# Store of the memory keys behind the seventh attention step, the gate's mix of extra tokens on VectorE, and 22 products of a constant ahead of the first weights

### Which function is being tuned?

```python
def memory_kv(mem, g, w, kg):                      # keys of the 256 memory tokens, normalised by head
    kv = rms_norm(mem, g) @ w
    mk, mv = jnp.split(kv, 2, axis=-1)
    mk = rms_norm(mk.reshape(n, m, X_HEADS, HEAD_DIM), kg)
    return mk, mv.reshape(n, m, X_HEADS, HEAD_DIM)     # both are outputs, too

def chunk_spatial_gate(u, vn, w_s, b_s):           # second layer: u * (tril(W) vn + b)
    w = jnp.tril(w_s[:, :L, :L])
    mixed = jnp.einsum('gij,ncjgd->ncigd', w, vc) + b_s[:, :L].T[None, None, :, :, None]
    return u * mixed.reshape(n, t, B_WIDTH)

# each layer: x += [mixer(h), memory_attention(h)] @ W_out;  x += conv_ffn(x)
# layer 0: mixer = attention in a window of 128 (12 heads);  layer 1: mixer = chunk_spatial_gate
```

### Which lines change?

Three things are changed.

1. `mul` of the memory keys of layer 0 (their second half) goes from step 0 to step 4, and their store, with ScalarE's wait for them, from step 0 to before step 6. That of layer 1 stays where it was, as a step of its own.
2. The 6 extra tokens of the gate are mixed on VectorE: a product with broadcast weights (216 columns), a reduction, an addition of the bias, right behind the normalisation of `vg`. Six transposes and six matmuls of TensorE, two copies of VectorE and four small additions go. GpSimd lays out the weights with 12 copies and a mask, some hundred microseconds earlier, and their DMA becomes a broadcast to all partitions.
3. TensorE starts with 22 products of the constant `ones` into the bank of the sums, as soon as `ones` is set.

```diff
@@ schedule()
                 s.append(("half_mul", ("mk", 1)))
                 use("mk", 1)
+                s.append(("store_mk", 1))
...
-            then = [("v_turn",), ("sum", ("mk", 0)), ("root", ("mk", 0)), ("half_mul", ("mk", 0)), ("mul", ("mk", 0))]
+            then = [("v_turn",), ("sum", ("mk", 0)), ("root", ("mk", 0)), ("half_mul", ("mk", 0))]
+        if i == 4:
+            then = [("mul", ("mk", 0))]
+        if i == 6:
+            s.append(("store_mk", 0))
@@ sync: loads
-                            ("ws_t", ws_t), ("ws_e", ws_e), ("bb", bb)):
+                            ("ws_t", ws_t), ("bb", bb)):
                 sp.dma_start(t[:], d[name]).then_inc(late_landed, 16)
+            sp.dma_start(ws_e[:].rearrange("p j g i -> p (j g i)"),
+                         d["ws_e"].rearrange("j g i -> (j g i)").partition_broadcast(P)).then_inc(late_landed, 16)
@@ gpsimd
-            pool.affine_select(out=ws_e[:, :, :], in_=ws_e[:, :, :], compare_op=ALU.is_ge, fill=0.0, base=0,
-                               pattern=[[0, 4], [1, 6]], channel_multiplier=-1).then_inc(masked, 1)
-            pool.wait_ge(masked, 2)
+            for half in range(2):
+                lanes = slice(64 * half, 64 * half + 64)
+                for t in range(6):
+                    pool.tensor_copy(w_ext[lanes, t].rearrange("p i j -> p j i"), ws_e[lanes, :, (2 * t + half) // 3, :]) \
+                        .then_inc(w_ext_laid, 1)
+            pool.wait_ge(w_ext_laid, 12)
+            pool.affine_select(out=w_ext[:, :, :, :], in_=w_ext[:, :, :, :], compare_op=ALU.is_ge, fill=0.0, base=0,
+                               pattern=[[0, 6], [1, 6], [-1, 6]], channel_multiplier=0).then_inc(masked, 1)
@@ tensor
+            pe.wait_ge(zeroed, 1)
+            for _ in range(22):
+                pe.matmul(ps[:, B_STAT, 0:P], ones[:, :], ones[:, :], start=True, stop=True)
...
@@ tensor gate_turn(), gate_mix()
-                pe.wait_ge(v_extracted, 1)
-                for t in range(6):
-                    bank = B_TURN if t < 4 else B_VALUE
-                    ins = pe.transpose(ps[0:6, bank, (t % 4) * P:(t % 4 + 1) * P], v_ext[:, t, :], ident)
...
-                pe.wait_ge(gate_took, 4)
+                pe.wait_ge(gate_took, 2)
...
-                for t in range(6):
...
-                    ins = pe.matmul(ps[:, B_TURN, at:at + 6 * n].rearrange("p (g n) -> p g n", g=n),
-                                    vn_ext[0:6, t * P:(t + 1) * P], ws_e[0:6, g0:g0 + n, :], start=True, stop=True)
@@ scalar
-                if key[0] == "mk":
-                    act.wait_ge(normed, nth("mul", key))
-                    store(o["mem_k"][key[1]], mem_k[:, key[1]])
+            def store_mk(l):
+                act.wait_ge(normed, nth("mul", ("mk", l)))
+                store(o["mem_k"][l], mem_k[:, l])
@@ vector mul(("vg",))
-                    dve.tensor_copy(v_ext[:, :, :], z[:, VG:VG + 6, T - GATE_EXT:T]).then_inc(v_extracted, 1)
+                    dve.wait_ge(masked, 2)
+                    extra = z[:, VG:VG + 6, T - GATE_EXT:T].unsqueeze(2).broadcast_to([P, 6, 6, 6])
+                    own_step(TT(gate_prod[:, :, :, :], extra, w_ext[:, :, :, :], ALU.mult))
+                    own_step(dve.tensor_reduce(mixed[:, :, P:LIVE], gate_prod[:, :, :, :], AX, ALU.add))
+                    TT(mixed[:, :, P:LIVE], mixed[:, :, P:LIVE], bb[:, :, P:LIVE], ALU.add)
@@ vector gate_turn(), gate_sum()
-            def gate_turn():
-                dve.wait_ge(gate_turned, 1)
-                dve.tensor_copy(vn_ext[0:6, 0:512], ps[0:6, B_TURN, :]).then_inc(gate_took, 1)
-                dve.tensor_copy(vn_ext[0:6, 512:768], ps[0:6, B_VALUE, 0:256]).then_inc(gate_took, 1)
...
-                    TT(mixed[:, ts, P:LIVE], ext, bb[:, ts, P:LIVE], ALU.add)
...
-                    TT(mixed[lanes, ts, P:LIVE], ext, bb[lanes, ts, P:LIVE], ALU.add)
```

More of the change, by code:

```diff
@@ L427, in hybrid_step @@
         ws_t = put("ws_t", [P, 4, P])
-        ws_e = put("ws_e", [6, 4, 6])
+        ws_e = put("ws_e", [P, 6, 4, 6])
+        w_ext = put("w_ext", [P, 6, 6, 6])
+        gate_prod = put("gate_prod", [P, 6, 6, 6])
         bb = put("bb", [P, 6, LIVE])
         st = put("st", [P, 4, 3, 2])
-        v_ext = put("v_ext", [P, 6, 6])
         g = put("g", [P, NF, LIVE])
@@ L448, in hybrid_step @@
         vn_tok = put("vn_tok", [P, 768])
-        vn_ext = put("vn_ext", [6, 768])
         mixed = put("mixed", [P, 6, LIVE])
@@ L487, in hybrid_step @@
         gelued, masked = sem("gelu_done"), sem("gate_weights_masked")
-        v_extracted, gate_turned, gate_took = sem("gate_ext_gathered"), sem("gate_turned"), sem("gate_turned_taken")
+        w_ext_laid, gate_turned, gate_took = sem("gate_ext_weights_laid"), sem("gate_turned"), sem("gate_turned_taken")
         gate_mixed, gate_summed, gate_done = sem("gate_mixed"), sem("gate_summed"), sem("gate_multiplied")
@@ L838, in gate_turn @@
                     bank = B_SCORE + t // 4
-                    pe.transpose(ps[:, bank, (t % 4) * P:(t % 4 + 1) * P], z[:, VG + t, CHUNK], ident)
-                pe.wait_ge(v_extracted, 1)
-                for t in range(6):
-                    bank = B_TURN if t < 4 else B_VALUE
-                    ins = pe.transpose(ps[0:6, bank, (t % 4) * P:(t % 4 + 1) * P], v_ext[:, t, :], ident)
+                    ins = pe.transpose(ps[:, bank, (t % 4) * P:(t % 4 + 1) * P], z[:, VG + t, CHUNK], ident)
                 ins.then_inc(gate_turned, 1)
             def gate_mix():
-                pe.wait_ge(gate_took, 4)
-                pe.wait_ge(masked, 2)
+                pe.wait_ge(gate_took, 2)
+                pe.wait_ge(masked, 1)
                 for t in range(6):
@@ L851, in gate_mix @@
                     g0, n = (2 * t) // 3, 2 if t in (1, 4) else 1
-                    pe.matmul(ps[:, B_SCORE + b, i * P:(i + n) * P].rearrange("p (g n) -> p g n", g=n),
-                              vn_tok[:, t * P:(t + 1) * P], ws_t[:, g0:g0 + n, :], start=True, stop=True)
-                for t in range(6):
-                    b, i = t // 3, GATE_SLOT[t % 3]
-                    g0, n = (2 * t) // 3, 2 if t in (1, 4) else 1
-                    at = b * 24 + i * 6
-                    ins = pe.matmul(ps[:, B_TURN, at:at + 6 * n].rearrange("p (g n) -> p g n", g=n),
-                                    vn_ext[0:6, t * P:(t + 1) * P], ws_e[0:6, g0:g0 + n, :], start=True, stop=True)
+                    ins = pe.matmul(ps[:, B_SCORE + b, i * P:(i + n) * P].rearrange("p (g n) -> p g n", g=n),
+                                    vn_tok[:, t * P:(t + 1) * P], ws_t[:, g0:g0 + n, :], start=True, stop=True)
                 ins.then_inc(gate_mixed, 1)
@@ L1032, in _ @@
                   "mv_turn": mv_turn, "exp": exp, "take": take, "tap2": tap2, "tap0": silu,
-                  "gelu": gelu, "gate_turn": gate_turn, "mul": mul, "evict": evict}
+                  "gelu": gelu, "gate_turn": gate_turn, "mul": mul, "store_mk": store_mk, "evict": evict}
             for kind, *a in STEPS:
@@ L1275, in tap0 @@
                 STT(out=cc, in0=ab[:, 0:T], scalar=c(at), in1=cc, op0=ALU.mult, op1=ALU.add).then_inc(tapped, 1)
-            def gate_turn():
-                dve.wait_ge(gate_turned, 1)
-                dve.tensor_copy(vn_ext[0:6, 0:512], ps[0:6, B_TURN, :]).then_inc(gate_took, 1)
-                dve.tensor_copy(vn_ext[0:6, 512:768], ps[0:6, B_VALUE, 0:256]).then_inc(gate_took, 1)
             def gate_sum(part):
                 if part == 0:
-                    dve.wait_ge(late_landed, N_LATE)
                     dve.wait_ge(gate_mixed, 1)
@@ L1290, in gate_sum @@
                     main = ps[:, B_SCORE + part, 0:2 * P].rearrange("p (t n) -> p t n", t=2)
-                    ext = ps[:, B_TURN, 24 * part:24 * part + 12].rearrange("p (t n) -> p t n", t=2)
-                    TT(mixed[:, ts, P:LIVE], ext, bb[:, ts, P:LIVE], ALU.add)
                     TT(mixed[:, ts, 0:P], main, bb[:, ts, 0:P], ALU.add).then_inc(gate_summed, 1)
@@ L1298, in gate_sum @@
                     main = ps[lanes, B_SCORE:B_SCORE + 2, (2 + half) * P:(3 + half) * P]
-                    ext = ps[lanes, B_TURN, 0:48].rearrange("p (b i n) -> p b i n", b=2, i=4)[:, :, 2 + half]
-                    TT(mixed[lanes, ts, P:LIVE], ext, bb[lanes, ts, P:LIVE], ALU.add)
                     ins = TT(mixed[lanes, ts, 0:P], main, bb[lanes, ts, 0:P], ALU.add)
@@ L1307, in gate_mul @@
                 TT(z[:, t, LEAD:T], mixed[:, t, :], z[:, t, LEAD:T], ALU.mult).then_inc(gate_done, 1)
-            do = {"gate_turn": gate_turn, "half_mul": lambda key: head_keys(key, 0), "evict": evict,
+            do = {"half_mul": lambda key: head_keys(key, 0), "evict": evict,
                   "add_squares": add_squares, "x_tree": x_tree, "reduce": reduce, "mul": mul, "scale": scale, "ext_fill": ext_fill, "top": top, "pnorm": pnorm,
```

### What does the profiler show before the change?

One profiled execution on the slowest core, in us unless ns is written; L12 is line 12 of the kernel. 1 busy time (PEld: TensorE's weight loads), 2 busy tenths in 40 slices (PEclk: granted clock), 3 DMA queues, 4 the chain that ended last, 5 costly groups with the idle time before them and its releaser, 6 DMA issues. The chain is left out here.

```text
span 420.0 us, 8435 instructions; the slowest of 8 cores (413.4 to 420.0 us)
## 1 busy us (share of the span) xinstructions
PE 404.9 (96%) x3242; PEld 384.7 (92%) x3242; DVE 163.2 (39%) x520; ACT 102.6 (24%) x237; POOL 66.5 (16%) x223
## 2 busy tenths in 40 slices
PE   2999988999999999999999999999999999999997
PEld 2998856778999999999999998989999999999997
DVE  1467865652743333333111154544433333330000
ACT  2223134443132222222000135611422212220000
POOL 1059900000002222222000000000022222220000
PEclk9999998999999999999999999899999999999999
DMA  7999999221699888998899986398989898989700
GB/s 190 310 319 318 322 319 310 86 98 51 228 316 297 289 287 280 291 265 266 265 282 309 314 302 202 128 141 257 297 280 302 280 284 284 273 258 278 250 15 13
DMA packets 31715, 103.49 MB, mean 246 GB/s; under 512 B 3996, under 2 KB 5660, under 8 KB 31548
## 3 DMA queue, kind: packets, MB, share of 16 engines
q1 hardware_dynamic: 28956, 100.02, 76.9%
q10 hardware_dynamic: 2720, 2.94, 2.3%
HBM read 100.30 MB, written 2.90 MB: 246 GB/s over the span
## 5 line engine op out<-in xcount | busy, mean ns | idle before, releaser
L662 PE MATMUL ps<-h,w 128*128 128x134 f32 (+2 forms) x1824 | 226.1, 286 | 8.1 <-DMA w<-in_w 8.1
L662 PEld LDWEIGHTS ps<-h,w 128*128 128x128 f32 x1824 | 220.6, 194 | 12.0 <-DMA w<-in_w 8.4
L662 PE MATMUL ps<-g,w 128*128 128x134 f32 x704 | 81.0, 277 | 0.0
L662 PEld LDWEIGHTS ps<-g,w 128*128 128x128 f32 x704 | 80.8, 189 | 0.0
L598 POOL COPY state_out<-a_buf 128x4 f32<-128x4 f32 x44 | 8.2, 186 | 218.5 <-DVE a_buf L1088 218.5
L993 ACT ACTIVATE c_buf<-a_buf,cst 128x136 f32<-128x136 f32 x44 | 22.0, 500 | 84.5 <-DVE a_buf L1088 82.7
L1075 DVE TENSOR_TENSOR x<-x,ps 128x134 f32<-128x134 f32 (+1 forms) x32 | 9.4, 294 | 80.0 <-PE ps L662 80.0
L1087 DVE TENSOR_TENSOR a_buf<-ps,factors 128x4 f32<-128x4 f32 x44 | 7.2, 163 | 78.1 <-PE ps L662 77.6
L662 PE MATMUL ps<-z,w 128*128 128x136 f32 (+1 forms) x256 | 30.7, 279 | 0.7 <-DVE z L1307 0.7
L662 PEld LDWEIGHTS ps<-z,w 128*128 128x128 f32 x256 | 30.0, 190 | 1.6 <-DVE z L1307 0.9
L662 PE MATMUL ps<-hm,w 128*128 128x256 f32 x128 | 31.1, 389 | 0.0
(11 more groups left out here) (141 smaller groups left out, 260.9 us busy)
## 6 DMA issues: line engine op xcount, KB each, us to landing
w<-in_w SPq DMA_DIRECT2D x169, 512.0 KB, 5.7
w<-in_w SPq DMA_DIRECT2D x16, 384.0 KB, 5.1
mem_x<-in_mem_t SPq DMA_DIRECT2D x1, 1024.0 KB, 20.5
x<-in_x_t SPq DMA_DIRECT2D x2, 272.0 KB, 5.9
out_y<-x ACTq DMA_DIRECT2D x4, 136.0 KB, 1.7
w<-in_w SPq DMA_DIRECT2D x2, 256.0 KB, 7.1
x_halo<-in_x_halo SPq DMA_DIRECT2D x2, 256.0 KB, 15.8
s_mk<-in_s_mk SPq DMA_DIRECT2D x1, 512.0 KB
```

The lines of the kernel that those rows point to most:

```text
L662: ins = pe.matmul(unit_out(b), w[:, n % RING, (k - k0) * P:(k - k0 + 1) * P], operand, start=(k0 + i == 0), stop=(k0 + i == end))
```

### How fast was the old version?

| | before |
|---|---|
| median of 2 runs | 421.7 us (421.34 to 422.05) |
| the profiled execution | 421.71 us; its slowest core's span 420.0 us |
| spans of the 8 cores | 413.4 to 420.0 us, mean granted clock 1.000 to 0.991 |
| busy, share of the span | TensorE 96%, VectorE 39%, ScalarE 24%, GpSimd 16% |
| waits of TensorE over 0.6 us | for first weights 7.4 and 0.7, in step 2 of the attention 1.5 and 1.6, behind the gate 0.7 |
| stretch of 60 to 70 us | TensorE busy 6.88 us, granted clock 0.83 (0.50 from 64 to 67 us) |
| stretch of 268 to 272 us | TensorE busy throughout, granted clock 0.69, then 0.50 |
| second half of the memory keys on VectorE, from 58.41 us | reciprocal 1.75 us, multiplication 0.48 us |
| first constant set by GpSimd | at 0.79 us, 0.20 us |

### Did it help?

Faster: a run takes 1.8% less time than it did.

The changed kernel takes 413.87 us (median of 11 runs, 412.37 to 416.94), the kernel before 421.26 us beside it (median of 10). The ratio is 0.9818 with a 95% interval of 0.9786 to 0.9851: about 7.7 us, or 1.8% (1.5 to 2.1%), faster. The profiled executions took 413.2 us and 421.71 us.

A forecast was written before the change was run, and what follows sets the result against it. TensorE, busy 96% of the span, was taken as the bound. Attention 3.1 and 1.5 us, gate 2.5 and start 2.0 sum to 9.1 us, 412.6 us; with VectorE's give-back 413.0 us, range 409.5 to 417.0 us.

The forecast's parts named there:

- The waits behind the keys: First attention, step 2: TensorE's waits of 1.51 and 1.61 us both go without VectorE's second key half, 3.1 us gained.
- The clock behind those waits: First attention: TensorE's half speed (0.50 from 64 to 67 us) after the two waits goes too, about 1.5 us gained.
- The 2.2 us of VectorE come back in step 4, where it is half idle.: First attention: VectorE's moved second key half (1.75 + 0.48 us) lands in step 4; no loss was put on it.
- The gate: Gate: six turns, six products, shorter VectorE sums and the wait for dropped copies leave TensorE's path, 2.5 us gained.
- fits into its 1.3 us of idle time: Gate: VectorE's new work for the extra tokens fits into its 1.3 us of idle time there.
- the six turns: Gate: TensorE loses six turns, 0.5 us by when its next product starts.
- VectorE's shorter sums: Gate: these take about 0.4 us off TensorE's 0.70 us wait.
- The start: TensorE's start: about 4 us of slow work behind the sum of squares shrink to 2, 2.0 us gained.
- That they might end late: Start: the 22 products, taking 12 us or less, may end a little behind the first weights; the data wait absorbs it.
- VectorE, busy 92% from 40 to 50 us, may give back some of the start's gain.: After the start: busy VectorE may return part of the gain, so 413.0 us was said instead of 412.6 us.
- A gain of over 2%: Whole kernel: faster by over 2% got chance 0.52, within 2% 0.46, slower 0.02.

### Why was the prediction nearly right: three mechanisms held, one step failed, and two sizes were off?

**Main cause.** The kernel is 7.7 us faster because TensorE, busy 96% of the span, lost idle time, slow time and small steps from its own stream in three places: the first layer's attention, the second layer's gate, and the start. Undoing one part at a time gives their shares, as differences of ratio times 421.3 us: with the memory keys and their store back in step 0 the kernel loses 3.9 us, with the gate's extra tokens back on TensorE 2.2 us, without the products 1.5 us. They sum to 7.6 us. Each has an interval of some 1.9 us either way (an estimate from the intervals of the two ratios in it), so that the one for the products is not clear of zero by itself; with the products alone on the kernel before, the gain was 1.4 us, interval -0.3 to 3.2. So the traces carry the split: between equal TensorE starts on the slowest core the three places gained 3.9, 2.6 and 2.1 us. The largest, the keys, is mostly two waits of 1.5 and 1.6 us in step 2 of the first attention (one ahead of its scores, one ahead of the first turn of probabilities).

**The waits behind the keys, forecast 3.1 us.** The size was right, the cause half right. The prediction let both waits go with VectorE's second half of the keys (2.2 us); each has a cause of its own. With only that half back in step 0 and the store left late, the scores of step 2 waited 1.48 us again and the turn did not; with the store, for which ScalarE had stood ahead of its first exponential, back as well, both waited. So the turn's 1.6 us came off through the moved store.

**The clock behind those waits, forecast 1.5 us.** Right for the core that it was read from, and the time bears it out as far as it can: 3.1 and 1.5 less the 0.8 us of the failed step below are 3.8 us, and putting keys and store back cost 3.9 us. With both waits in the kernel the granted clock fell behind them (to 0.50, the lower level, 1.2 GHz) on 17 of 24 cores in three traces; with the 1.5 us wait alone on 1 of 8; with neither on none of 32. From the scores of step 1 to those of step 5 that is 17.8 to 19.1 us on cores whose clock fell, against 16.3 to 16.4 us on cores that kept it, before. The Trainium skill, "TensorE: Matmul & The Clock Gate", Part 1, has it that the default state is throttled and activity releases the throttle. The falls of step 2 agree, as TensorE had just stood 1.5 and 1.6 us. But idle time is not needed for a fall: later in the same attention the clock fell on one core of each of two kernels (at 86.2 and 89.3 us) with TensorE busy throughout, behind products of 24 columns, and in the gate it fell behind products of 8 columns.

**"The 2.2 us of VectorE come back in step 4, where it is half idle."** This step failed. They cost TensorE 0.8 us on every core: the moved reciprocal stood ahead of a copy that TensorE needed (wait 0.77 us; the scores of steps 5 and 7 lie 7.89 us apart, against 7.06). Nor was it the place alone: put at the end of step 4, the same work delayed the next maximum, ScalarE's exponentials and its copy, and TensorE waited 0.83 us in step 6. A half-idle share says nothing of a free piece of 2.2 us in a chain that goes round VectorE and ScalarE every 3.5 to 4.1 us. This 0.8 us is the largest part of what the forecast missed.

**The gate, forecast 2.5 us for six turns, six products and shorter sums less on TensorE's path.** The mechanism was right and the size a little high: 2.2 us by the runs; 2.1 us between the same two TensorE starts on cores at full clock, 2.6 us on cores where the clock falls in that stretch. The term that was mis-sized is VectorE's new work "fits into its 1.3 us of idle time": 0.96 us (0.38 + 0.38 + 0.20) in place of a copy of 0.18 us pushed its output copies back, and TensorE's turns wait 0.3 us for them and start 0.4 us later. On cores with a slow clock TensorE comes later and no wait shows, which is why the slowest core's trace of before hid it. There two other terms missed by a little and about cancelled: the six turns took 0.65 us (273.48 to 274.13 us) where 0.5 was put, and VectorE's shorter sums brought 0.3 us where 0.4 was put.

**The start, forecast 2.0 us.** Right that TensorE began at half speed (eight records in 2.18 us) and that 22 products end that before the first weights (1.09 us); 2.1 us gained on the core that was read, 1.5 us in the time. Core by core the two traces differ by anything from a gain of 2.7 us to a loss of 0.7 us, as the weights' arrival differs as well: one core of the kernel before (14.42 us, against 15.10 us after), whose data came early, was at full speed by the sum of squares anyway. The mean start of the product behind the first head sum moved by 1.0 us, from 16.7 us in two kernels without the products to 15.7 us in six with them. The latest core of a kernel moved by 1.5 us, from 18.6 to 17.1 us in the mean, and the slowest core sets the time. The products took 7.80 us on the core that was read, not 12, as they got to full speed at 6.6 us. That they might end late cost nothing there: the first weights were used 1.3 us later than before, and the sum of squares still waited 0.6 us for its data.

**"VectorE, busy 92% from 40 to 50 us, may give back some of the start's gain."** It gave back nothing on the slowest core: from the head sum to the scores of step 0 TensorE took 33.42 us before and 33.43 us after.

**The number.** 413.0 us was forecast and 413.87 us measured; the sum without its deduction was 9.1 us, against 7.7 us measured. The 0.4 us deducted for VectorE brought the number closer for a reason that did not hold: that part was luck. A gain of over 2% was called a little more likely than a smaller one; the measured 1.8% lies below it, and its interval (1.5 to 2.1%) does not decide. By the undone parts the keys brought 3.9 us instead of 4.6 (the 0.8 us above), the gate 2.2 instead of 2.5, and the start, which was read off a single, slow core, 1.5 instead of 2.0.

What stays open is why the clock falls on some cores and not on others behind the same idle time or the same short products, and whether the rest of the wait in step 4 could be had by splitting the reciprocal in pieces; neither was tried.

### What carries over to other kernels?

When an in-order engine stores or waits for a side product in the middle of a tight loop, look whose next step stands behind it; moving the wait alone, away from the work, removed one of the two waits here, and moving the work the other. Idle time of a helper engine in a loop is not a place to put work until its longest free piece is known: compare the piece to be moved with the gaps between the steps that the bound engine waits for. With several cores and the slowest as the metric, read a stretch on all cores before pricing it: the slowest core's trace shows the bad luck as well as the kernel.

### What did the runs show of the hardware?

- TensorE's half speed at the start does not show in the granted clock of the page, which reads 1.00 from 0 us; it shows only in the length of equal products. The two units of 32 records behind the sum of squares, on core 1 of the kernel before (at full speed) and then core 2 (its records start 0.23 us apart until 16.1 us and 0.12 us apart from there), the same program and execution; the granted clock of both stretches reads 1.00:

```profile
10.26 3.87 PE L662 MATMUL ps<-h,w 128*128 128x136 f32 x32
```

```profile
12.68 5.58 PE L662 MATMUL ps<-h,w 128*128 128x136 f32 x32
```

- How long the first slow stretch lasts differs by core: all 44 records of the products took 6.74 to 7.94 us over the eight cores after, and on core 0 of the six kernels that have them 6.78 to 8.01 us. The Trainium skill, "TensorE: Matmul & The Clock Gate", Part 1, says that how many matmuls start cold varies from run to run; the spread on core 0 agrees.
- A second fall of the clock lies in the gate's stretch, behind eight products of 8 columns (two records of 0.37 us together for most of them), with no wait of TensorE over 0.3 us ahead of it, on 6 of 8 cores before and 3 of 8 after (there the three slowest cores). Where it falls, TensorE needs 6.50 us from the sum for `vg` to the gate's turns, where it does not 5.25 us after and 4.83 us before.
- A third place shows on 2 of 64 cores: behind products of 24 columns in the late first attention, without any idle time of TensorE. Here is the core of the kernel without the products; the last row's eight records take 1.89 us on its other cores:

```profile
84.94 1.07 PE L829 MATMUL ps<-p_t,v_new 4*128 4x24 f32 x8
85.94 0.91 PE L789 MATMUL ps<-tables,s_exp 128*128 128x128 f32 x4
86.64 3.36 PE L677 MATMUL ps<-hm,w 128*128 128x256 f32 x8
```
